# A decoder layer with a mixture of experts: another order for a round's first picks, for the inverse root and for the end

### Which function is being tuned?

```python
def rmsnorm(x, g):
    y = x * lax.rsqrt(jnp.mean(x * x, axis=-1, keepdims=True) + EPS)
    return y * g
...
        x = x + merged @ w_out[l]
        x = x + grouped_moe(rmsnorm(x, g_ffn[l]), w_router, router_bias,
                            w_exp_gate[l], w_exp_up[l], w_exp_down[l])
    return rmsnorm(x, g_final)
...
def grouped_moe(h, ...):
    scores = sigmoid(t @ w_router)            # (256, 16)
    # two experts per token, out of the best group of four; combine = their weights
    for e in range(N_EXPERTS):
        a = silu(t @ w_gate[e]) * (t @ w_up[e])       # (1024 x 512) each
        y = y + (a * combine[:, e:e + 1]) @ w_down[e] # (512 x 1024)
```

### Which lines change?

- The inverse root for a pair of columns (`root_of_tokens`) has one operation for the first guess, makes -v/2 once, and takes a pointer operand for each of the two tokens' columns in an iteration. The first half's sum of squares is scaled ahead.
- The scalar engine copies the turned block of `x` between the two last squares of the second half, not after them.
- In the first pair of a round, `pick` makes chunks 0 and 1; chunks 2 and 3 follow between gate's two halves. On the vector engine `rest_of_x` 2 and 3 stand before the four operations on the weights, not behind them.
- The last pair's second half of the scatter goes to banks 6 and 7 and no longer waits for the additions of the first half.
- The last squares are taken by quarters as each addition is done. The vector engine multiplies only tile 0 of `x` by the final gain ahead of the root; tile 1 is scaled and multiplied in one operation after it. The output leaves in four stores of half a tile instead of two.

```diff
@@ -347,7 +347,6 @@
         gate_sig, expert_act = sem("gate_sig"), sem("expert_act")
         a_done, a_read = sem("a_done"), sem("a_read")
         down_hi_ready, down_read = sem("down_hi_ready"), sem("down_read")
-        residual_ready = sem("residual_ready")
         scat_done, scat_read = sem("scat_done"), sem("scat_read")
         out_ready = [sem(f"out{t}_ready") for t in range(TT)]
         stored = sem("stored")
@@ -508,10 +507,12 @@
                 with sp.Fori(1, ROUNDS) as r:
                     with sp.Fori(0, PAIRS // QUAD) as q:
                         load_quad(r * (PAIRS // QUAD) + q, q * QUAD)
-            for t in (1, 0):
-                sp.wait_ge(out_ready[t], 1)
-                sp.dma_start(out[0, t * P:(t + 1) * P, :], final[:, t, :]).then_inc(stored, 16)
-            sp.wait_ge(stored, 16 * TT)
+            for c in range(2):
+                cols = slice(c * HALF, (c + 1) * HALF)
+                for t in (1, 0):
+                    sp.wait_ge(out_ready[t], c + 1)
+                    sp.dma_start(out[0, t * P:(t + 1) * P, cols], final[:, t, cols]).then_inc(stored, 16)
+            sp.wait_ge(stored, 16 * 2 * TT)
 
 
         @block.gpsimd
@@ -675,6 +676,8 @@
                                            accum_out=ss_half[:, 2 * half + t:2 * half + t + 1])\
                                 .then_inc(squares_done, 1)
                             act.wait_ge(squares_done, n_square[0])
+                            if half == 1 and t == 0:
+                                round_turned(x2_t, 4, 6, 15, gain_t[2])
                 elif what == "side":
                     kind = n
                     if kind == "mem_squares":
@@ -734,7 +737,6 @@
                         act.wait_ge(cao_done, k + 1)
                         act.activation(y_hi[2][:, k, :], bank[7][:, 0:SEQ], ACT.Copy).then_inc(cao_read, 1)
 
-            round_turned(x2_t, 4, 6, 15, gain_t[2])
             act.wait_ge(logits_done, 1)
             act.wait_ge(root_ready, 3)
             act.wait_ge(consts_made, 3)
@@ -787,10 +789,19 @@
             with act.If(many > SLOTS):
                 with act.Fori(1, ROUNDS) as r:
                     round_(r)
-            act.wait_ge(residual_ready, 1)
-            squares(x)
+                act.wait_ge(scat_read, 4 * PAIRS * ROUNDS)
+            for n in range(4):
+                c, t = n // 2, n % 2
+                act.wait_ge(scat_read, 4 * (PAIRS - 1) + (n + 1))
+                n_square[0] += 1
+                act.activation(sig[:, :], x[:, t, c * HALF:(c + 1) * HALF], ACT.Square,
+                               accum_out=ss_half[:, n:n + 1]).then_inc(squares_done, 1)
+                act.wait_ge(squares_done, n_square[0])
             act.wait_ge(root_ready, 4)
-            act.activation(final[:, 0, :], final[:, 0, :], ACT.Copy, scale=y_x[:, 0:1]).then_inc(out_ready[0], 1)
+            for c in range(2):
+                cols = slice(c * HALF, (c + 1) * HALF)
+                act.activation(final[:, 0, cols], final[:, 0, cols], ACT.Copy, scale=y_x[:, 0:1])\
+                    .then_inc(out_ready[0], 1)
 
 
         @block.tensor
@@ -1072,10 +1083,10 @@
             pe.matmul(rk[2], ones, hot[:, 0, :], start=True, stop=False)
             pe.matmul(rk[2], ones, hot[:, 1, :], start=False, stop=True).then_inc(rank_done, 1)
 
-            def pick(g):
+            def pick(g, chunks=range(4)):
 
                 pe.wait_ge(hots_ready, g + 1)
-                for c in range(4):
+                for c in chunks:
                     if isinstance(g, int) and g == 0:
                         pe.wait_ge(xn_rest, TT * (c + 1))
                     if not isinstance(g, int) or g > 0 or c >= 2:
@@ -1128,9 +1139,10 @@
                 pe.wait_ge(down_read, i * 2 + (c + 1))
                 for t in range(TT):
                     n = c * 2 + t
-                    if not isinstance(i, int) or i * 4 + n >= 2:
+                    apart = p == PAIRS - 1 and c == 1
+                    if not apart and (not isinstance(i, int) or i * 4 + n >= 2):
                         pe.wait_ge(scat_read, i * 4 + (n - 1))
-                    dst = bank[4 + t][:, :]
+                    dst = bank[(6 if apart else 4) + t][:, :]
                     token = hot_t[p % 2][:, t * P:(t + 1) * P]
                     cols = slice(c * 512, (c + 1) * 512)
                     pe.matmul(dst, token, down_hi[:, cols], start=True, stop=False)
@@ -1150,6 +1162,8 @@
                         pe.wait_ge(ct_read, i)
                     for h in range(2):
                         if kind == 0:
+                            if p == 0 and h == 1:
+                                pick(g, (2, 3))
                             pe.wait_ge(pick_read, g * 4 + (2 * h + 2))
                         enter(bank[kind], p % GROUP * P, 6 * j + 2 * kind, h, quad)
                 if p > 0:
@@ -1182,7 +1196,9 @@
                         scatter(i, p, c)
 
             def round_(r):
-                pick(r * (PAIRS // GROUP))
+                if not isinstance(r, int):
+                    pe.wait_ge(scat_read, r * (4 * PAIRS))
+                pick(r * (PAIRS // GROUP), (0, 1))
                 for p in range(PAIRS):
                     pair(r, p)
 
@@ -1207,6 +1223,20 @@
 
             def flat(b):
                 return b[:, :, :].rearrange("p a s -> p (a s)")
+
+            def root_of_tokens(v, y, n, ready):
+
+
+                w = small[:, 154:156]
+                dve.tensor_scalar(y.bitcast(I32), v.bitcast(I32), -0.5, float(0x5f3759df), ALU.mult, ALU.add)
+                then(dve.tensor_scalar(w, v, -0.5, None, ALU.mult))
+                for i in range(3):
+                    for t in range(TT):
+                        last = dve.scalar_tensor_tensor(n[:, t:t + 1], y[:, t:t + 1], y[:, t:t + 1], w[:, t:t + 1],
+                                                        ALU.mult, ALU.mult)
+                    then(last)
+                    then(dve.scalar_tensor_tensor(y, n, 1.5, y, ALU.add, ALU.mult))
+                dve.engine_nop().then_inc(ready, 1)
 
             def root(ss, v, y, n, width, ready=None):
 
@@ -1306,6 +1336,9 @@
                         last.then_inc(merged_ready, 1)
                         dve.wait_ge(merged_ready, 2 * ["da", "ca"].index(name) + half + 1)
                 elif u.startswith("w_out"):
+                    if u == "w_out1":
+                        dve.wait_ge(squares_done, 6)
+                        then(dve.tensor_scalar(ss_x, ss_half[:, 0:2], 1.0 / D, EPS, ALU.mult, ALU.add))
                     dve.wait_ge(job_done, n + 1)
                     cols = slice(int(u[-1]) * HALF, (int(u[-1]) + 1) * HALF)
                     for t in range(TT):
@@ -1477,8 +1510,8 @@
                                          gain_t[2][:, k:k + 1], None, ALU.mult)
             last.then_inc(x2_t_ready, 1)
             dve.wait_ge(squares_done, 8)
-            then(dve.tensor_tensor(ss_x, ss_half[:, 0:2], ss_half[:, 2:4], ALU.add))
-            root(ss_x, v_x, y_x, n_x, D, root_ready)
+            then(dve.scalar_tensor_tensor(v_x, ss_half[:, 2:4], 1.0 / D, ss_x, ALU.mult, ALU.add))
+            root_of_tokens(v_x, y_x, n_x, root_ready)
 
 
             def first_max(src, width, dst):
@@ -1564,12 +1597,13 @@
                                   comb[:, :, 2 * p:2 * p + 2].unsqueeze(3).to_broadcast(shape), ALU.mult)\
                     .then_inc(hotc_ready, 1)
 
-            def add_scatter(i, c):
-
+            def add_scatter(i, c, last=False):
+
+                first = 6 if last and c == 1 else 4
                 cols = slice(c * 512, (c + 1) * 512)
                 for t in range(TT):
                     dve.wait_ge(scat_done, i * 4 + (2 * c + t + 1))
-                    dve.tensor_tensor(x[:, t, cols], x[:, t, cols], bank[4 + t][:, :], ALU.add)\
+                    dve.tensor_tensor(x[:, t, cols], x[:, t, cols], bank[first + t][:, :], ALU.add)\
                         .then_inc(scat_read, 1)
 
             def rest_of_down(i, p, c):
@@ -1607,7 +1641,7 @@
                     rest_of_down(i, p, c)
                 if p == PAIRS - 1:
                     for c in range(2):
-                        add_scatter(i, c)
+                        add_scatter(i, c, last=True)
 
             def round_(r):
                 stage_hot(r * (PAIRS // GROUP), 0)
@@ -1615,14 +1649,13 @@
                     pair(r, p)
 
             stage_hot(0, 0)
-            rest_of_x(1)
+            for c in range(1, 4):
+                rest_of_x(c)
             then(dve.tensor_tensor(comb, score, hot, ALU.mult))
             both = note[:, 128:130]
             then(dve.tensor_reduce(both, comb, AX_X, ALU.add))
             then(dve.reciprocal(both, both))
             then(dve.tensor_tensor(comb, comb, both.unsqueeze(2).to_broadcast([P, TT, N_EXPERTS]), ALU.mult))
-            for c in (2, 3):
-                rest_of_x(c)
             for p in range(PAIRS):
                 pair(0, p)
             dve.wait_ge(routed, 1)
```

(22 more changed lines are left out.)

### Where does the old version spend its time?

How to read it: one execution, slowest core, us unless ns; L and a number is a source line. 1 busy time by engine, 2 the same in 40 slices (tenths; PEclk the granted TensorE clock), 3 DMA queues, 4 the chain that set the end, 5 groups by cost and what they waited for, 6 DMA issues and landing times.

```text
span 541.5 us, 6884 instructions
## 1 busy us (share of the span) xinstructions
PE 501.0 (93%) x2721; PEld 341.3 (63%) x2721; DVE 255.5 (47%) x458; ACT 201.6 (37%) x320; POOL 114.7 (21%) x75
## 2 busy tenths in 40 slices
PE   0899999999999999999999988999999999999790
PEld 0898799888998788888888553353435343533240
DVE  2775765467456786853662551221222132213035
ACT  3775643335344667755343520121012110301012
POOL 7253434423133334333533000000000000000000
PEclk9999999999999999999999999999999999999996
DMA  8996444442144444447666959999999999999952
GB/s 311 345 385 228 156 155 156 156 156 102 56 157 156 156 155 156 156 158 243 273 244 257 373 206 362 424 420 422 421 421 420 422 420 422 420 422 421 421 208 82
DMA packets 38141, 149.24 MB, mean 276 GB/s; under 512 B 3516, under 2 KB 5976, under 8 KB 25816
## 3 DMA queue, kind: packets, MB, share of 16 engines
q1 hardware_dynamic: 37904, 148.20, 69.9%
q10 hardware_dynamic: 200, 0.54, 0.3%
HBM read 147.68 MB, written 1.05 MB: 275 GB/s over the span
## 4 chain that ended last, share of the span: by engine, by line
PE 80%; DVE 8%; DMA 6%; ACT 3%; issue 2%; ACTq 0%; DVEq 0%
PE bank L1106 18%; PE bank L1117 9%; PE bank L857 9%; PE bank L859 9%; PE bank L858 9%; DMA slot<-in_w_exp_up_dram 5%; PE bank L849 4%; PE bank L850 4%; PE bank L851 4%; PE bank L1087 3%; PE bank L885 2%; PE bank L1136 1%; PE bank L1137 1%; DMA rows<-in_hg_lower_bounds_dram 1%; ACT w_hi L598 1%
## 5 line engine op out<-in xcount | busy, mean ns | idle before, releaser
L404 POOL TENSOR_TENSOR w_lo<-slot,w_hi 128x1024 fp32r<-128x1024 f32 x42 | 104.8, 2496 | 173.4 <-ACT w_hi L598 173.4
L598 ACT ACTIVATE w_hi<-slot 128x1024 fp32r<-128x1024 f32 x84 | 88.3, 1058 | 91.5 <-PE bank L859 61.1
L1106 PE MATMUL bank<-slot,picked 128*64 128x512 f32 x448 | 112.0, 593 | 2.7 <-DMA slot<-in_w_exp_gate_dram 2.7
L404 DVE TENSOR_TENSOR w_lo<-slot,w_hi 128x1024 fp32r<-128x1024 f32 x42 | 59.7, 1424 | 40.8 <-ACT w_hi L598 40.0
L1106 PEld LDWEIGHTS bank<-slot,picked 128*64 128x64 f32 x448 | 36.3, 137 | 57.3 <-issue 57.2
L857 PE MATMUL bank<-w_hi,act_hi 128*128 128x512 f32 x176 | 71.2, 404 | 0.0
L859 PE MATMUL bank<-w_hi,act_lo 128*128 128x512 f32 x176 | 68.8, 391 | 0.0
L858 PE MATMUL bank<-w_lo,act_hi 128*128 128x512 f32 x176 | 68.6, 390 | 0.0
L1117 PE MATMUL bank<-slot,a_t 128*64 128x512 f32 x256 | 57.0, 596 | 0.5 <-ACT a_t L772 0.5
L849 PE MATMUL bank<-act_hi,w_hi 128*128 128x256 f32 x160 | 46.3, 290 | 0.3 <-DVE act_lo L1240 0.3
L850 PE MATMUL bank<-act_lo,w_hi 128*128 128x256 f32 x160 | 45.7, 285 | 0.0
(11 more groups left out here) (250 smaller groups left out, 712.4 us busy)
## 6 DMA issues: line engine op xcount, KB each, us to landing
slot<-in_w_exp_gate_dram SPq DMA_DIRECT2D x32, 1024.0 KB, 14.9
slot<-in_w_exp_down_dram SPq DMA_DIRECT2D x32, 1024.0 KB, 21.0
slot<-in_w_in_dram SPq DMA_DIRECT2D x13, 2048.0 KB, 8.4
slot<-in_w_exp_up_dram SPq DMA_DIRECT2D x24, 1024.0 KB, 17.0
slot_half<-in_w_exp_up_dram SPq DMA_DIRECT2D x8, 1024.0 KB, 19.7
slot<-in_w_branch_dram SPq DMA_DIRECT2D x3, 2048.0 KB, 7.9
slot<-in_w_mem_kv_dram SPq DMA_DIRECT2D x2, 2048.0 KB, 7.7
slot<-in_w_out_dram SPq DMA_DIRECT2D x2, 2048.0 KB, 7.8
```

The costliest lines, as they stand in the source:

```text
L404: eng.tensor_tensor(w_lo[g % 4][:, :].rearrange(as_, n=width), src, w_hi[g % 4][:, :].bitcast(F32).rearrange(as_, n=width), ALU.subtract)\
L598: act.activation(w_hi[g % 4][:, :].rearrange(as_, n=width), src, ACT.Copy).then_inc(hi_ready, 1)
L1106: last = pe.matmul(b[e * SLOTS:(e + 1) * SLOTS, :], picked[:, k, s0 + e * SLOTS:s0 + (e + 1) * SLOTS], ws[e][:, j, :], start=(k == 0), sto ...
```

### How fast was the old version?

| | before |
|---|---|
| measured time, median | 544.01 us |
| the profiled execution's own time | 543.26 us |
| its span in the profile | 541.5 us |
| granted TensorE clock, mean | 0.992 |
| TensorE busy | 501.0 us, 93% |
| vector engine busy | 255.5 us, 47% |
| scalar engine busy | 201.6 us, 37% |
| DMA share by slice (40 slices of 13.5 us), first to last | 8996444442144444447666959999999999999952 |
| chain that ended last | PE 80%, DVE 8%, DMA 6%, ACT 3% |

### Did it help?

The kernel now needs 0.58% more time.

The changed kernel takes 546.5 us in the median of 7 runs (546.02 to 548.75), the kernel before 543.97 us (543.39 to 545.25): ratio 1.0058, 95% interval 1.0039 to 1.0076, so 2.5 us slower. The profiled execution took 546.5 us, with a span of 544.5 us.

The account below looks back on a forecast made before the run. The weight stream was taken to set the pace between the first pair of experts and the end; 2.4 - 0.1 - 1.6 = 0.7 us more gave 544.7 us from 544.0. Predicted: 544.6 us, range 542.9 to 545.9.

Parts of the forecast that it names:

- The end follows the moment from which the weight stream is unbroken: First pair of experts to the end: whatever delays the moment the stream never runs dry again delays the end equally.
- Gate's first half waits for the cast: Start of round: gate's first half waits for the vector engine's cast at 318.84, so starts about 319.1, 0.5 us earlier.
- Up's first half comes 2.4 us later: Start of round: gate's second half starts about 325.5 against 323.1, so the loads of 330.13 are issued 2.4 us later.
- The shorter root ahead of the scores gives 0.1 us: Ahead of the scores: the shorter root gives at most 0.1 us, since the logits end at nearly the same time.
- The end gains 1.6 us: End: root ends near 534.4 instead of 536.4, four issues eat about 0.4 us, last store half as large; 1.6 us gained.
- The sum: Whole kernel: 2.4 - 0.1 - 1.6 = 0.7 us more, from 544.0 to 544.7 us, no real change.
- The forecast's rival: End: four stores queue or the root gains nothing, end gives only 0.7 us, time 545.7 us; slower by over 0.3%: 0.22.

### Why was the prediction wrong?

The forecast was 544.6 us (its sum gave 544.7 us), no real change, with a range from 542.9 to 545.9 us; measured were 546.5 us against 543.97 us, so 2.5 us slower. **The main cause is the split of the first picks**, with picks 2 and 3 made between gate's two halves: with the split alone in the old kernel the time was 546.9 us against 543.75 us, and with it taken out of the new kernel 544.06 us against the same 543.75 us.

- *The end follows the moment from which the weight stream is unbroken.* Right. In the profiles the time from the issue of down's first loads to the end of the span is 211.4 us before, 211.0 us after, 211.5 us with the split alone (335.06 to 546.6), 211.6 us with the split and the vector engine's reading of bank 0 moved ahead (332.51 to 544.1), and 211.6 us with the split and six filling products ahead of gate (336.55 to 548.1). What was lost ahead of that issue was never given back.
- *Gate's first half waits for the cast, the end of the vector engine's reading of bank 0, and then picks 2 and 3 and a copy stand exposed before its second half.* The mechanism was right: between gate's two halves lay 3.1 us in the new kernel, with the split alone and with the reading of bank 0 moved ahead. With that reading moved ahead the time was 545.8 us, 1.1 us less than with the split alone.
- *Up's first half comes 2.4 us later: gate starts 0.5 us earlier, and then 3.0 us lie between its halves.* This term was mis-sized: the loads came 3.4 us later from the start of the span, and 4.2 us later counted from the transposes of `x` (32.34 against 28.15 us), which began between 301.18 and 302.58 us in the eight traces. The 3.1 us between the halves came nearly as forecast; the earlier start did not. Gate started 0.9 us later than before (18.54 against 17.61 us after the transposes) and not 0.5 us earlier. What was left out is TensorE's clock. In the new kernel the ranks (the small products ahead of the picks) and picks 0 and 1 ran at 0.52 of it after 2.06 us of idle, so the scalar engine's copy of pick 1 ended only as gate began. With the split alone the picks kept the full clock and gate did start 0.55 us earlier, but its first half ran at 0.50 after 2.60 us of idle and took 5.2 us and not 3.6 us. The old order absorbs a low clock in the picks: with the split taken out it was there, gate came only 0.35 us later than before, and the time was 544.06 us.
- *The shorter root ahead of the scores gives 0.1 us.* Wrong in sign: the scores came 5.02 us after the transposes of `x` and not 4.75 us, so 0.27 us later. The root itself became shorter (2.2 us against 2.5 us), but the scalar engine's copy between the two squares, which had to wait 0.43 us for TensorE, delayed its start. With that copy back behind both squares the ranks began 0.54 us earlier.
- *The end gains 1.6 us.* This step failed most plainly. The last squares were ready as forecast, 5.2 us after the last product of down and not 7.2 us. The root was to end 2.0 us earlier and did not: the vector engine stood still for 1.6 us between the two products by the final gain, and the scaling began only 0.7 us earlier, counted from the last product of down (9.4 against 10.1 us). Four issues instead of two (1.81 us against 0.85 us) left 0.4 us of the span (211.0 against 211.4 us). Outside the span 2.0 us were spent in the new kernel and 1.76 us before; in the profiled executions of all kernels with the new end it was 2.0 to 2.15 us and of all with the old end 1.74 to 1.8 us. That takes back another 0.2 us, so only some 0.2 us of the 1.6 us came.
- *The sum.* 2.4 - 0.1 - 1.6 was forecast as 0.7 us. The traces have 3.4 us later at down's loads, 0.4 us won at the end and 0.2 us outside the span: 3.2 us between the two profiled executions (546.5 and 543.26 us), and 2.5 us between the medians. The forecast's rival, an end that gives only 0.7 us, named the right side but again with 2.4 us for the start, and its own terms make 545.6 us and not the 545.7 us given.

What stays open: why the low clock came once at the ranks, once in the picks and once in gate's first half, how often each happens in the runs without a profile, and whether the split makes it likelier at all. The stretch up to the ranks is the same in the kernel before and in the three kernels with the split put into it, with 1.77 to 1.78 us of idle; after it the kernel before stayed at full clock in its one trace, and two of the three fell to 0.50 in the picks. The changed kernel's runs lie in two groups, 546.0 to 546.5 and 547.6 to 548.8 us; their mean granted clocks, 0.985 to 0.990 and 0.983 to 0.986, overlap, and there is a trace of the faster group alone. What the vector engine waits for in the gap at the end is open too; shown is that the gap goes with the instructions' places: sixteen empty operations put far ahead of it moved it from between the two products to before the first.

### What carries over to other kernels?

Before work is slipped between two halves of a product to start the first half sooner, look up every wait of that half: here a 0.15 us cast on another engine held it, and the slipped-in work cost its full length plus the copy behind it, 3.1 us in all. Put what frees the stream's buffers first, and count a delay of that moment in full where the stream is full until the end. Saved work behind a branch at a program's end can be eaten by a standstill that appears in no sum of durations (1.6 us here), so look in the trace for idle time named "issue" there.

### What did the runs show of the hardware?

- Idle stretches of TensorE of 1.8 to 2.6 us were followed, in the traces of all seven other kernels, by one stretch at half the granted clock (6.8 us of it in the changed kernel, 3.4 us with the split alone), in some only after 2 to 2.5 us of work. The length of the idle does not decide it: after 1.78 us the trace of the kernel before stays at 1.00, and so do the picks with the split alone, while with the split and the earlier cast they fall to 0.50. Matrix products of 256 columns then start 0.21 us apart and not 0.12 us, and half a gate takes 5.2 us and not 3.6 us.
- Sixteen empty operations some 200 us earlier moved a standstill of the vector engine at the end from between two products (1.59 us) to before the first (2.42 us), while its end stayed 2.4 to 2.5 us behind the last addition to `x`.
- Two scalar_tensor_tensor operations with a pointer operand on one column each take 0.35 us together, as much as two operations on both columns; so the root's iterations gained nothing (0.59 us each before and after), and its 0.3 us came from the first steps.
- A filler of 448 float32 columns is two matrix products and held TensorE for 0.77 us.
